# SyncE's wait ahead of the conv stage's weight loads: gather 60 in place of gather 62

## The chip, the cores and the metric

The kernel runs on the 8 cores of one Trainium2 chip. Every core computes 32 of the 256 tokens by itself, with its own copy of all weights, and no core waits for another. The metric is the device time of the slowest core in microseconds (us); lower is better. A change of under about 1% can't be told from none in single runs of this kernel.

## The reference

Two layers over a residual stream of 256 tokens by 1024 channels. The first has gated spatial mixing beside latent attention, the second a Conformer convolution (first pointwise product `pw1` with a gated unit, causal convolution of width 31, RMSNorm, SiLU, second pointwise product `pw2`). Behind each stands a PEER layer: product keys pick 16 of 16,384 experts for each token and head, and the experts' rows are fetched and used:

```
q = (xb @ w_q).reshape(T, PEER_HEADS, 2, PEER_HALF)
s = jnp.einsum('thcd,chnd->thcn', q, sub_keys)
...
act = jax.nn.gelu(jnp.einsum('thkd,td->thk', expert_u[idx], xb))
return jnp.einsum('thk,thkd->td', gate * act, expert_v[idx])
```

## The kernel before

A core works on a window of 62 tokens in the first layer (its own 32 and 30 ahead of them that the convolution needs) and on its 32 in the second. Four stages follow one another: the mixing layer, PEER layer 0, "the middle" (the conv stage and the queries of PEER layer 1), and PEER layer 1.

**Gathers.** PEER layer 0 has 4 steps of 16 gathers, numbered 0 to 63; layer 1 has 2 steps, gathers 64 to 95. A gather (L470, GpSimd, an indirect DMA) fetches up to 128 rows of 8 KB, one expert's u and v each, into one of eight buffers `uv` in `sb_arena`, one row to a partition. In layer 0 the last gather of each step (15, 31, 47, 63) has two tokens in place of four, and so 64 rows, into partitions 0 to 63 (`gather_rows`). Gather n waits until TensorE has used the buffer's last content (`uv_used`). When a gather has landed (`uv_landed`), VectorE takes its dot products (L1206), ScalarE makes the gated activations (L957, L964), and TensorE adds up the value rows (L627). Gather 60 lands in buffer 4, gather 62 in buffer 6.

**Weights.** Every other weight comes in slabs of 128 partitions by at most 4 KB, through a ring of 21 slots (`sb_ring`), issued by SyncE (SP) in the order of one list (`slab_plan`). Of the list, slabs 45 to 60 are `pw1`, 61 to 68 are `pw2`, 69 to 84 are `w_q1`. Slab n waits for its slot (`slab_used` at n-20). Slabs 53 to 56, the third quarter of `pw1`, are not SyncE's: GpSimd loads them with one DMA of 2 MB (L487) that it issues behind gather 63. SyncE issues slabs up to 52 during the first queries, and then, ahead of slab 57, waits for a late gather of layer 0 before it goes on. Behind that wait, in order, are slabs 57 to 60, slab 61's place in the list with the second set of keys (1 MB, L397, which also waits until layer 0's scores are done), and slabs 61 to 65. Their slots were left free by the first layer's queries. From slab 66 on each waits until TensorE has used up a slab of `pw1`.

**Around the change.** The DMA queues: q0 holds what GpSimd issues (gathers and the 2 MB load), q1 what SyncE issues. After gather 63, TensorE's sums are copied and turned, VectorE adds them to the residual stream (L1256, L1097), and the first `pw1` block starts (L522). `pw1` is used in four blocks of four slabs (slabs 45 to 48, 49 to 52, 53 to 56, 57 to 60), then come the convolution on VectorE and GpSimd, `pw2`, and `w_q1` in two blocks of eight slabs. Layer 1's first gathers wait for the indices of its first step, which VectorE's search for the best keys ends.

Of the kernel before, what the change touches and what calls it, by code (L numbers as in the profile page):

```python
# [70 lines left out]
STEPS = [PH // s for s in SIDE]  # L71
PER_GATHER = [P // (TOPK * s) for s in SIDE]
GROUPS = 16
# [58 lines left out]
def build(nc, t):  # L132
    plan, first = slab_plan()
    ctx = ExitStack()
    with ctx:
# [5 lines left out]
        def S(name):  # L141
            if name not in sems:
                sems[name] = ctx.enter_context(nc.semaphore(name))
            return sems[name]
# [152 lines left out]
        def slab_src(name, k):  # L297
            if name == "w_in_lat":
                return t["w_in"][0, k * P:(k + 1) * P, 2 * GH * GD:INW]
            if name in ("w_in_gm", "w_in_gm2"):  # L300
                k += GM_FIRST if name == "w_in_gm2" else 0
                return t["w_in"][0, k * P:(k + 1) * P, 0:2 * GH * GD]
            if name == "w_uq":
                return t["mla_w_uq"][0, k * P:(k + 1) * P, :]
            if name == "w_ukv":
                return t["mla_w_ukv"][0, k * P:(k + 1) * P, :]
            return t[name][k]
# [5 lines left out]
        def by_pool(n):  # L313

            return 0 <= n - first["pw1"] - PW1_EARLY < POOL_SLABS
# [20 lines left out]
        def by_tile(v, name, tokens):  # L336

            _, _, slots, width, _ = BLOCKS[name]
            return v[:, 0:width // P * P].rearrange("p (c t k) -> p t c k", t=P // slots, k=slots)[:, :, :, 0:tokens]
# [30 lines left out]
        @block.sync  # L370
        def _(sp):
            sp.dma_start(gains[:, :], t["gains"]).then_inc(S("in_gains"), 16)
            for n, (name, k, width) in enumerate(plan):
                if n == first["pw1"] + PW1_EARLY + POOL_SLABS:

                    g = GROUPS * STEPS[0] - 2
                    sp.wait_ge(S(f"uv_landed{g % UV}"), 16 * (g // UV + 1))
                if by_pool(n):
                    continue
                if n >= RING:  # L380

                    sp.wait_ge(S("slab_used"), n - RING + 1)
                if n in X_CUTS[:-1]:

                    to = X_CUTS[X_CUTS.index(n) + 1]
                    sp.dma_start(x_all[:, n:to, :], t["xT"][:, n:to, :]).then_inc(S(f"in_x{n}"), 16)
                sp.dma_start(ring[:, n % RING, 0:width], slab_src(name, k)).then_inc(S(f"slab_landed{n % RING}"), 16)
                if n == first["w_in_lat"] + KC - 1:
                    sp.dma_start(consts[:, :], t["consts"]).then_inc(S("in_const"), 16)
                if n == first["w_ukv"] + KVCH - 1:  # L390
                    sp.dma_start(gm_w, t["gm_w"]).then_inc(S("in_gmw"), 16)
                if n == first["w_out"]:
                    sp.dma_start(keys[:, :, :], t["keys0"]).then_inc(S("in_keys"), 16)
                if n == first["pw2"]:

                    sp.wait_ge(S("scored"), STEPS[0])
                    sp.dma_start(keys[:, :, :], t["keys1"]).then_inc(S("in_keys"), 16)  # L397
            sp.wait_ge(S("y_added"), 2)
            sp.dma_start(t["out"], x_own[:, :, :]).then_inc(S("stored"), 16)
            sp.wait_ge(S("stored"), 16)  # L400
# [108 lines left out]
        def multiply(pe, name, b, src, chunks):  # L509

            at, _, slots, width, span = BLOCKS[name]
            blk = at + b
            if chunks[0] == 0 and blk >= 2:

                pe.wait_ge(S("block_copied"), blk - 1)
            for k in chunks:
                pos = (KC * b + k) * span
                for n in range(pos // SLAB, -(-(pos + span) // SLAB)):
                    slab_ready(pe, first[name] + n)
                for tile in range(P // slots):  # L520
                    n, col = divmod(pos + tile * width, SLAB)
                    a = pe.matmul(bank[4 + blk % 2][tile * slots:(tile + 1) * slots, 0:width], src[:, k, 0:slots],  # L522
                                  slab(name, n)[:, col:col + width], start=k == 0, stop=k == KC - 1)
                if (pos + span) % SLAB == 0:
                    a.then_inc(S("slab_used"), max(1, span // SLAB))
# [1047 lines left out]
```

## Time and profile before

| | us |
|---|---|
| median of 3 runs | 471.97 |
| lowest, highest | 469.87, 473.47 |
| the profiled execution: time of the run | 471.31 |
| the profiled execution: span of the slowest core (core 0) | 469.5 |
| spans of the other cores | 461.5 to 468.8 |
| TensorE busy | 343.4 (73%) |
| VectorE busy | 236.9 (50%) |
| ScalarE, GpSimd busy | 133.9 (29%), 116.3 (25%) |
| moved by DMA | 145.92 MB, mean 311 GB/s |

The span runs from the first to the last instruction of a core; the run's time has some 1.8 us around it. Busy shares are averages over the four stages. The chain of waits that ended last is 41% DMA, 31% TensorE and 15% VectorE; nearly all of its DMA part is gathers. All rows below are of core 0, the slowest.

### The profile page before, as it was taken

How to read it: one execution, taken by the hardware profiler on the slowest of the kernel's cores; microseconds unless marked ns; L12 is line 12 of the kernel's file. 1: busy time of each engine (PE TensorE's matmuls, PEld its weight loads, DVE VectorE, ACT ScalarE, POOL GpSimd, SP SyncE). 2: the span in 40 equal slices, each digit the busy share in tenths (PEclk: the TensorE clock that was granted, in tenths of full speed). 3: DMA queues.
4: the chain of work that ended last, by engine and by line, in shares of the span. 5: the costliest groups of instructions: out<-in, count | busy, mean ns of one | idle time of the engine just before them, and what ended most of it. 6: DMA issues, size and time to landing. Idle time of an engine off the chain costs nothing.

```text
span 469.5 us, 5073 instructions; the slowest of 8 cores (461.5 to 469.5 us)
## 1 busy us (share of the span) xinstructions
PE 343.4 (73%) x1733; PEld 114.2 (24%) x1733; DVE 236.9 (50%) x613; ACT 133.9 (29%) x361; POOL 116.3 (25%) x179
## 2 busy tenths in 40 slices
PE   6999788486797795677578768598865287566664
PEld 3434444351121111111101112255633011110110
DVE  1553642835945773378434343349354397434442
ACT  2153442643412141114211111144241424211111
POOL 2221000161334233232323230006104333423200
PEclk9999999978769758777966577889895555955555
DMA  7999999999999999999999999999972999999992
GB/s 192 284 329 339 330 328 326 329 342 316 337 344 305 331 339 343 281 345 339 340 282 336 336 341 296 315 316 341 340 234 87 304 325 342 341 339 343 339 336 120
DMA packets 27403, 145.92 MB, mean 311 GB/s; under 512 B 3184, under 2 KB 3568, under 8 KB 15088
## 3 DMA queue, kind: packets, MB, share of 16 engines
q0 software_dynamic: 14128, 100.67, 65.1%
q1 hardware_dynamic: 13248, 44.92, 29.4%
q8 instruction: 14, 0.23, 0.2%
q14 instruction: 13, 0.11, 0.1%
HBM read 145.44 MB, written 0.13 MB: 310 GB/s over the span
## 4 chain that ended last, share of the span: by engine, by line
DMA 41%; PE 31%; DVE 15%; ACT 7%; issue 5%; POOL 0%; SPq 0%; DVEq 0%; POOLq 0%; ACTq 0%
DMA sb_arena<-uv,sb_idx 40%; PE wide L522 8%; PE bank L627 7%; DVE sb_junk L1206 5%; PE bank L686 2%; PE wide L617 2%; PE bank L688 1%; DVE sb_arena L1441 1%; PE bank L703 1%; DMA sb_ring<-w_in 1%; ACT sb_wv L964 1%; PE bank L500 1%; PE wide L545 1%; DVE sb_arena L359 1%; PE bank L742 1%
## 5 line engine op out<-in xcount | busy, mean ns | idle before, releaser
L1206 DVE SCALAR_TENSOR_TENSOR sb_junk<-wide,sb_arena 128x1024 bf16<-128x1024 f32 x96 | 117.6, 1224 | 140.9 <-DMA sb_arena<-uv,sb_idx 105.3
L627 PE MATMUL bank<-sb_arena,sb_wv 128*64 128x512 f32 (+1 forms) x512 | 127.1, 713 | 81.1 <-ACT sb_wv L964 79.2
L470 POOL DMA_INDIRECT sb_arena<-uv,sb_idx x96 | 92.2, 960 | 251.0 <-PE bank L627 164.6
L617 PE MATMUL wide<-sb_stack,sb_sel 96*128 96x512 bf16 x192 | 80.1, 513 | 6.3 <-issue 6.3
L957 ACT ACTIVATE sb_acts<-sb_dots 128x1 f32<-128x1 f32 x96 | 19.5, 203 | 202.9 <-DVE sb_junk L1206 202.8
L627 PEld LDWEIGHTS bank<-sb_arena,sb_wv 128*64 128x64 f32 (+1 forms) x512 | 21.8, 152 | 148.6 <-ACT sb_wv L964 142.7
L522 PE MATMUL wide<-sb_ring,sb_h_win 128*64 128x256 f32 (+1 forms) x384 | 42.2, 414 | 6.0 <-ACT sb_stack L911 2.3
L617 PEld LDWEIGHTS wide<-sb_stack,sb_sel 96*128 96x128 bf16 x192 | 12.6, 107 | 97.7 <-issue 83.0
L964 ACT ACTIVATE sb_wv<-sb_gate_w,sb_acts 128x4 f32<-128x4 f32 x96 | 28.5, 297 | 3.2
L522 PEld LDWEIGHTS wide<-sb_ring,sb_h_win 128*64 128x64 f32 (+1 forms) x384 | 22.7, 138 | 20.6 <-issue 4.4
L359 POOL TENSOR_TENSOR sb_arena<-sb_arena,sb_consts 128x992 f32<-128x992 f32 x3 | 6.5, 2164 | 39.9 <-DVEq L1446 39.9
L1239 DVE TENSOR_TENSOR sb_arena<-sb_arena,sb_stack 64x1024 f32<-64x1024 f32 (+1 forms) x6 | 7.2, 1219 | 13.5 <-ACT sb_stack L911 12.4
L500 PE MATMUL bank<-sb_warm_rows,sb_ones 128*128 128x256 f32 x40 | 13.2, 459 | 0.0
L686 PE MATMUL bank<-sb_ring,sb_arena 128*128 128x288 f32 x32 | 11.3, 482 | 1.2 <-DMA sb_ring<-w_in 1.2
L1268 DVE TENSOR_SCALAR sb_arena<-sb_arena,sb_gains 128x256 f32<-128x256 f32 x8 | 2.9, 395 | 14.2 <-DMA sb_arena<-xT 14.2
L1441 DVE TENSOR_REDUCE sb_arena<-sb_arena 128x32 f32<-128x992 f32 x8 | 9.2, 1183 | 0.6
L500 PEld LDWEIGHTS bank<-sb_warm_rows,sb_ones 128*128 128x128 f32 x40 | 8.7, 233 | 3.2 <-issue 1.9
L598 PE MATMUL bank<-sb_consts,sb_scratch 128*128 128x16 f32 x12 | 3.0, 327 | 8.6 <-DVE sb_scratch L1189 8.6
L545 PE MATMUL wide<-sb_ident,sb_block_out 128*128 128x128 f32 x26 | 5.7, 309 | 4.7 <-ACT sb_block_out L869 4.1
L957 ACT ACT_TABLE_LOAD x6 | 7.7, 1283 | 4.1 <-DVE sb_junk L1206 4.1
L703 PE MATMUL bank<-sb_ring,sb_arena 128*128 128x512 f32 x16 | 8.8, 632 | 0.0
L1206 DVE DVE_READ_ACCUMULATOR sb_junk<-wide,sb_arena 128x1 f32 x96 | 8.0, 83 | 0.0
(246 smaller groups left out, 334.2 us busy)
## 6 DMA issues: line engine op xcount, KB each, us to landing
sb_ring<-w_q SPq DMA_DIRECT2D x32, 512.0 KB, 18.6
sb_ring<-pw SPq DMA_DIRECT2D x20, 512.0 KB, 17.9
sb_ring<-w_in SPq DMA_DIRECT2D x8, 512.0 KB, 16.7
sb_ring<-w_out SPq DMA_DIRECT2D x8, 512.0 KB, 20.4
sb_ring<-w_in SPq DMA_DIRECT2D x8, 336.0 KB, 7.9
sb_keys<-keys SPq DMA_DIRECT2D x2, 1024.0 KB, 18.8
sb_ring<-pw POOLq DMA_DIRECT2D x1, 2048.0 KB, 32.0
sb_arena<-uv,sb_idx POOLq DMA_INDIRECT x96, 20.6
```

The source lines that it names most:

```text
L359: return engine.tensor_tensor(conv_tile(c), windows, taps[:, c, :].unsqueeze(1).broadcast_to([P, OWN, TAPS]), ALU.mult)
L470: pool.indirect_dma_start(uv[n % UV][0:r, :], None, t[f"uv{layer}"], bass.IndirectOffsetOnAxis(ap=idx[0:r, sg, q:q + 1], axis=0)).then_inc ...
L500: pe.matmul(bank[where][:, 0:256], ones[:, :], warm_rows[:, :], start=True, stop=True)
L522: a = pe.matmul(bank[4 + blk % 2][tile * slots:(tile + 1) * slots, 0:width], src[:, k, 0:slots], slab(name, n)[:, col:col + width], start= ...
L617: a = pe.matmul(wide[n % 2][:, cols], sel[layer][:, col * P:(col + 1) * P], stack[which][:, cols], start=True, stop=True)
L627: a = pe.matmul(bank[0][tile * slots:(tile + 1) * slots, 0:width], wv[:, n % WV, at:at + slots], uv[n % UV][:, D + width * tile:D + width ...
L686: pe.matmul(bank[blk][:, 0:KVRANK + ROPE], h_all[:, k, blk * P:(blk + 1) * P], slab("w_in_lat", k)[:, QRANK:LAT], start=k == 0, stop=k == ...
L703: pe.matmul(bank[3][:, :], h_all[:, k, 0:P], wide_v, start=k == 0, stop=k == KC - 1)
L957: act.activation(acts[:, n:n + 1], dots[:, n:n + 1], ACT.Gelu_apprx_tanh).then_inc(S("gelued"), 1)
L964: act.activation(wv[:, n % WV, PAD:PAD + COLS], gate_w[:, sg % 2, COLS * q:COLS * (q + 1)], ACT.Copy, scale=acts[:, n:n + 1]).then_inc(S(" ...
L1206: dve.scalar_tensor_tensor(out=junk[:, :], in0=wide[n % 2][:, :], scalar=1.0, in1=uv[n % UV][:, 0:D], op0=ALU.mult, op1=ALU.mult, accum_ou ...
L1441: dve.tensor_reduce(conv_acc[:, c, :], conv_tile(c), AX.X, ALU.add).then_inc(S("conv_out"), 1)
```

## The change

SyncE's wait ahead of slab 57 is for the landing of gather 60 (buffer 4) in place of gather 62 (buffer 6). Nothing else differs: the same DMAs in the same order on each queue, the same buffers, the same number of instructions.

```diff
             for n, (name, k, width) in enumerate(plan):
                 if n == first["pw1"] + PW1_EARLY + POOL_SLABS:
 
-                    g = GROUPS * STEPS[0] - 2
+                    g = GROUPS * STEPS[0] - 4
                     sp.wait_ge(S(f"uv_landed{g % UV}"), 16 * (g // UV + 1))
                 if by_pool(n):
                     continue
```

## Rows read from the trace of the kernel before

**Rows 1.** The page's second part: GB/s in 40 slices of 11.7 us.
```profile
GB/s 192 284 329 339 330 328 326 329 342 316 337 344 305 331 339 343 281 345 339 340 282 336 336 341 296 315 316 341 340 234 87 304 325 342 341 339 343 339 336 120
```

**Rows 2.** Chain of waits, 289 to 307: start us, us, what.
```profile
276.48 23.63 DMA sb_arena<-uv,sb_idx
300.14 1.25 DVE sb_junk L1206 x2
...
306.95 0.69 PE wide L522
```

**Rows 3.** Waits of SP's queue: us in total, times, longest us.
```profile
SPq L387 <- DMA sb_arena<-uv,sb_idx: 213.7, 1, 213.7
...
SPq L387 <- PE wide L522: 32.7, 22, 6.1
```

**Rows 4.** Timeline of SP, 290 to 340: start us, us, what it issues.
```profile
297.51 2.23 SPq L387 DMA_DIRECT2D sb_ring<-pw  x5
299.79 0.54 SPq L397 DMA_DIRECT2D sb_keys<-keys  x1
300.38 10.36 SPq L387 DMA_DIRECT2D sb_ring<-pw  x7
```

**Rows 5.** Timeline of DVE: products of gathers 60 to 63, idle before and its releaser bracketed.
```profile
289.17 1.23 DVE L1206 SCALAR_TENSOR_TENSOR sb_junk<-wide,sb_arena 128x1024 bf16<-128x1024 f32 x1 [2.00 <-DMA sb_arena<-uv,sb_idx]
...
293.75 1.22 DVE L1206 SCALAR_TENSOR_TENSOR sb_junk<-wide,sb_arena 128x1024 bf16<-128x1024 f32 x1 [3.35 <-DMA sb_arena<-uv,sb_idx]
...
297.52 1.22 DVE L1206 SCALAR_TENSOR_TENSOR sb_junk<-wide,sb_arena 128x1024 bf16<-128x1024 f32 x1 [2.54 <-DMA sb_arena<-uv,sb_idx]
...
300.14 1.23 DVE L1206 SCALAR_TENSOR_TENSOR sb_junk<-wide,sb_arena 128x1024 bf16<-128x1024 f32 x1 [1.39 <-DMA sb_arena<-uv,sb_idx]
```

**Rows 6.** Engines by stretch; the last two numbers are DMA share and GB/s.
```profile
142.00:144.00 2.00, 1.60 (x10) 0.31 (x6) 1.68 (x3) 0.50 (x2) 1.40 (x3) 1.00 1.07 168
144.00:146.00 2.00, 2.00 (x11) 0.37 (x8) 0.33 (x3) 0.50 (x2) 0.96 (x1) 1.00 1.00 188
265.00:289.00 24.00, 19.44 (x50) 3.60 (x48) 8.93 (x16) 4.00 (x16) 5.47 (x6) 0.67 0.98 338
289.00:300.00 11.00, 6.30 (x28) 2.46 (x26) 3.70 (x6) 1.50 (x6) 0.00 (x0) 1.00 1.01 248
300.00:345.00 45.00, 39.69 (x344) 24.48 (x340) 23.97 (x38) 16.85 (x37) 11.15 (x11) 0.89 1.00 339
```

**Rows 7.** DMA queues, 297 to 300.2: packets, MB, share of 16 engines.
```profile
q0 software_dynamic: 198, 0.83, 98.5%
q1 hardware_dynamic: 1, 0.00, 0.3%
```

**Rows 8.** DMA queues, 300 to 302.
```profile
q0 software_dynamic: 124, 0.46, 57.4%
q1 hardware_dynamic: 89, 0.35, 43.4%
```

**Rows 9.** DMA queues, 302 to 309.
```profile
q1 hardware_dynamic: 569, 2.16, 91.0%
q0 software_dynamic: 48, 0.18, 7.4%
```

**Rows 10.** Timeline of POOL: its 2 MB load; and DMA issues, size and us to landing.
```profile
277.40 0.83 POOL L487 DMA_DIRECT2D sb_ring<-pw  x1
...
sb_ring<-pw POOLq DMA_DIRECT2D x1, 2048.0 KB, 32.0
```

**Rows 11.** Timeline of PE in the middle, idle before and its releaser bracketed.
```profile
316.49 3.67 PE L522 MATMUL wide<-sb_ring,sb_h_win 128*64 128x256 f32 x32
...
349.14 0.64 PE L522 MATMUL wide<-sb_ring,sb_h_win 128*32 128x256 f32 x8 [1.31 <-DMA sb_ring<-w_q]
350.32 0.64 PE L522 MATMUL wide<-sb_ring,sb_h_win 128*32 128x256 f32 x8 [0.54 <-DMA sb_ring<-w_q]
...
356.76 0.61 PE L598 MATMUL bank<-sb_consts,sb_scratch 128*128 128x16 f32 x2 [5.80 <-DVE sb_scratch L1189]
```

## Prediction

> **What bounds the kernel now.** I read the GB/s line of the page first. Through layer 0's gathers it stays near 330 to 345 and has four dips, four slices apart, to 305, 281, 282 and 296 [rows 1]: the DMA engines are the bound there, and something slows them at every sixteenth gather. The chain of waits around 300 says the same of one place: it rests on gather 63 from its issue at 276.48 until it has landed 23.63 us later, then runs through VectorE's product at 300.14, the sums and the residual stream, and reaches the first `pw1` block at 306.95 [rows 2]. So whatever lands gather 63 later moves the whole middle, and with it layer 1's gathers and the end, one for one, unless something downstream has room to give it back.
>
> SyncE's queue has one wait on a gather, of 213.7 us [rows 3]; this is the edited one, and it ends when gather 62 has landed, at 297.51, with five slab loads, the 1 MB of keys and more slabs issued at once behind it [rows 4]. The waits of VectorE's products give the landings of the last gathers: 60 at 289.17, 61 at 293.75, 62 at 297.52, 63 at 300.14 [rows 5].
>
> **What the change moves.** Nothing is added or removed. SyncE is released at 289.17 in place of 297.51, 8.3 us earlier. What moves forward are nine slabs (57 to 65) of 0.5 MB and the keys of 1 MB, some 5.5 MB on queue q1. On SyncE only slabs 66 and later stand behind them, and those wait for TensorE's use of `pw1` [rows 3], so they move only with the middle. No engine but SyncE passes the edited wait.
>
> *When the first rows arrive.* SyncE issued at 297.51, and up to 300.2 q1 had moved one packet [rows 4, 7]: 2.6 us from issue to bytes. So in the new kernel the loads begin to move at 289.2 + 2.6 = 291.8.
>
> *What is left of the gathers then.* A full gather is 128 rows over 16 engines, 8 rows on each; gather 63 is 4 rows on each. At 291.8 the last engine still has some of 61: 293.75 - 291.8 is 1.95 of the 4.58 us between the landings of 60 and 61 [rows 5], so 3 rows of 8. With 62 and 63 that makes 3 + 8 + 4 = 15 rows ahead of gather 63's landing.
>
> *What a load costs them.* Until gather 63 has landed, q0 now shares its engines with q1. Where the two met, from 300 to 302, q0 moved 124 packets and q1 89, in 57.4% and 43.4% of the engines' time [rows 8]: neither shuts the other out, and they come near to taking turns. I take one load row of 4 KB between two gather rows. At the 339 GB/s of 300 to 345 [rows 6], 21.2 on each of 16 engines, such a row takes 4096 B / 21.2 GB/s = 0.193 us. So 15 x 0.193 = 2.9 us later for gather 63.
>
> The bounds of this term. Below: the stretch 289 to 300 runs at 248 GB/s with a full DMA share, between stretches at 338 and 339 [rows 6]; 11 us x 91 GB/s, 1.0 MB, is missing. If the loads fill just what is missing, gather 63 loses nothing: 0. Below zero I see no way, as more traffic can't land a gather earlier. Above: turns of equal bytes, two load rows to a gather row, 30 x 0.193 = 5.8. I take 2.9, since rows 8 lie near one for one.
>
> What slows that stretch bears on which end is nearer. The half gather 15 shows the same without any load near: 168 and 188 GB/s at a full DMA share from 142 to 146 [rows 6], and the four dips of rows 1 lie one step of 16 gathers apart. So it is the 64-row gathers, which write partitions 0 to 63, and the engines are held, not idle, while it lasts. The Trainium skill says (page "SBUF — State Buffer", section "Door 1: The DMA port swizzle") that partitions 0 to 63 reach only half of the memory's DMA ports. By it, load rows for the other half could pass during gather 63's four rows for nothing; 11 rows would count, 2.1 us, and the sum would be 473.4. The measured half rate agrees with the rule; no row before shows two queues in such a stretch.
>
> *What the earlier loads bring.* `pw1`'s last quarter, `pw2`, the keys and the first of `w_q1` land earlier. Does anyone wait for them? In the middle TensorE waits for a weight at 349.14 and 350.32, 1.31 and 0.54 us; but then it stands idle 5.80 us until VectorE's search of the keys lets it go on at 356.76 [rows 11]. So the 1.85 us that earlier slabs can save lie beneath that wait: 0 on the path. If VectorE's search did not cover them they would be worth 1.85.
>
> *GpSimd's 2 MB load.* It shares q0 behind gather 63, landed at 277.40 + 32.0 = 309.4 and is first used at 316.49 [rows 10, 11], 7.1 us of room. From 300.1 it took 9.3 us, with the loads beside it. Under turns its 32 rows on an engine, each with a load row, take 64 x 0.193 = 12.4 from gather 63's landing, 3.1 more. The use moves by 2.9 along with the landing, so 4.0 of room remain: 0. Without that room the third `pw1` block would be the next to wait.
>
> **Sum.** +2.9 on the path, nothing back. The profiled run took 471.31 (span 469.5 and 1.8 around it), so 471.31 + 2.9 = 474.2. The median of the runs shown, 471.97, lies 0.7 above the profiled run, the runs spread from 469.87 to 473.47; against the median it is 0.5% slower, which one comparison can hardly tell from nothing: about 1%, 4.7 us, is what a measurement can tell.
>
> **Rivals.**
> - *The loads fit into the slow stretch.* For it: 1.0 MB of rate is missing there, and once q1 joins, at 300, the total rises over the 248 GB/s (q0 and q1 move 0.81 MB in 2 us, 403 GB/s [rows 8]). Against it: the DMA share is already full from 289 to 300 [rows 6], so an engine that takes a load row lets a gather row wait. Time: 471.3 to 472.3. Chance 0.25.
> - *The loads take more than their turn.* Place: the same 15 rows; it decides from two load rows to a gather row on. For it: from 302 to 309 q0 moved only 48 packets against q1's 569 [rows 9], though the 2 MB load was not done until 309.4. Against it: those may be the last rows on few engines, and rows 8 show near equal turns. Price 5.8: 477.1. Were the gathers held until the whole burst is through, 5.5 MB at 339 GB/s, it would be 16 us and 487. Chance 0.18, of which 0.04 beyond 480.
> - *Faster.* The freed 1.85 us at 349 to 350 reach the path on the core that is last, and the gathers lose nothing. Against it: VectorE's 5.80 us cover it [rows 11]. Time 471.31 - 1.85 = 469.5. Chance 0.04.
> - *Nothing moves.* If slab 57 waited for its slot or for the keys' condition, SyncE would stand there all the same. Its list of waits has none such ahead of the burst [rows 3, 4]. Time 471.3; chance 0.01.
>
> The forecast itself, +1 to +4.7, has the remaining 0.52.
>
> **How the numbers follow.** 474.2 is the likeliest case. The range must take in the rival that loses nothing, 471.3, less 1.0 for the runs' spread below the profiled run: 470.3; and the equal bytes, 477.1, with 0.5 of spread: 477.6. Left out are the further starving, the 1.85 gain and larger noise, under 2 in 10. Faster by over 1% than the median, below 467.3, no case reaches but by chance: 0.03. Slower by over 1%, above 476.7, is the second rival, 0.18, and the upper edge of the forecast: 0.20. Within 1%: 0.77.
>
> **What would show it.** SyncE's burst should start at gather 60's landing, near 289, and q1 move its first bytes 2.6 us later. The landing of gather 61 should move little (3 rows, 0.6 us), 62 by some 2.1, 63 by 2.9; the gaps between the products of 61, 62 and 63 tell it. From 292 to 302 the GB/s should lie well above 248. The `pw1` block should start at 306.95 + 2.9, with no wait for GpSimd's load at the third block, and the waits at 349 and 350 should shrink or go, without moving the index product at 356.76 except by the 2.9. The forecast is wrong if gather 63 lands as before (the first rival), over 5 us later (the second), or if it lands later and the end does not move, which would mean room downstream that I have not seen.

## The result and the profile after

The changed kernel takes 473.71 us (median of 17 runs) against 471.97 us before (17 runs): ratio 1.0041, 95% interval 1.0022 to 1.0060, or 1.9 us longer (1.0 to 2.8). The medians take in all runs, the ratio only those in the faster of the chip's two states. The profiled run took 471.74 us, its slowest core 469.9 us. The forecast was 474.2; the way and the place were right, and one term of the sum, what the load rows cost the gathers, was too big. The nearness of 474.2 and 473.7 is in part luck: 474.2 starts from the profiled run of the kernel before, 471.31, and from its median the same 2.9 us would have given 474.9.

SyncE's timeline on core 0 of the changed kernel, in the columns of [rows 4]:

```profile
289.51 2.50 SPq L387 DMA_DIRECT2D sb_ring<-pw  x5
292.05 0.64 SPq L397 DMA_DIRECT2D sb_keys<-keys  x1
292.74 18.61 SPq L387 DMA_DIRECT2D sb_ring<-pw  x7
```

The burst starts at gather 60's landing, 8.0 us earlier than in [rows 4]. The DMA queues of core 0 between 289.5 and 293.7 (first line), and between 293.7 and 296:

```profile
q0 software_dynamic: 196, 1.34, 102.4%
...
q0 software_dynamic: 72, 0.32, 58.3%
q1 hardware_dynamic: 54, 0.22, 38.2%
```

In the first stretch q1 moves nothing (it has no line); the loads' first bytes come 4.2 us after SyncE's issue, not 2.6. Then both queues share the engines. The products of gathers 60 to 63 on VectorE, as in [rows 5]:

```profile
289.51 1.23 DVE L1206 SCALAR_TENSOR_TENSOR sb_junk<-wide,sb_arena 128x1024 bf16<-128x1024 f32 x1 [1.78 <-DMA sb_arena<-uv,sb_idx]
293.87 1.22 DVE L1206 SCALAR_TENSOR_TENSOR sb_junk<-wide,sb_arena 128x1024 bf16<-128x1024 f32 x1 [3.13 <-DMA sb_arena<-uv,sb_idx]
298.45 1.22 DVE L1206 SCALAR_TENSOR_TENSOR sb_junk<-wide,sb_arena 128x1024 bf16<-128x1024 f32 x1 [3.35 <-DMA sb_arena<-uv,sb_idx]
301.20 1.22 DVE L1206 SCALAR_TENSOR_TENSOR sb_junk<-wide,sb_arena 128x1024 bf16<-128x1024 f32 x1 [1.52 <-DMA sb_arena<-uv,sb_idx]
```

From the first to the last it is 11.7 us on this core, 10.97 in [rows 5]. One core is a rough reading, so from here on I use the mean of the eight cores, and two profiles of either kernel: product 63 comes 10.9 and 10.7 us after product 60 before (10.8), 12.1 and 11.7 after (11.9). Gather 63 lands 1.1 us later.

TensorE in the middle, as in [rows 11]: the third `pw1` block, then the product of the indices.

```profile
316.94 3.67 PE L522 MATMUL wide<-sb_ring,sb_h_win 128*64 128x256 f32 x32
...
356.41 0.61 PE L598 MATMUL bank<-sb_consts,sb_scratch 128*128 128x16 f32 x2 [7.92 <-DVE sb_scratch L1189]
```

The two stops for `w_q` at 349.14 and 350.32 of [rows 11] are gone, and the wait for VectorE's key search has grown from 5.80 to 7.92 us. The product of the indices itself comes 0.35 us earlier than in [rows 11], though gather 63 landed 1.06 us later on this core; the forecast had it move with the landing. So the stretch from the first `pw1` product to it, 48.40 us, is 1.4 shorter. Engines in that stretch (the third number from the end is the granted clock, a mean over its two levels with 1.00 for 2.4 GHz), core 0 of the kernel before, core 0 of the changed one, and core 4 of the kernel before; then core 4's three stops for `w_q`:

```profile
306.95:356.76 49.81, 38.17 (x386) 23.83 (x386) 30.49 (x78) 19.20 (x40) 11.15 (x11) 0.91 0.83 280
```

```profile
308.01:356.41 48.40, 35.96 (x386) 22.43 (x386) 30.49 (x78) 19.18 (x40) 11.13 (x11) 0.95 0.80 278
```

```profile
308.05:356.43 48.38, 36.43 (x386) 22.18 (x386) 30.46 (x78) 19.19 (x40) 11.15 (x11) 0.95 0.85 289
```

```profile
347.43 0.64 PE L522 MATMUL wide<-sb_ring,sb_h_win 128*32 128x256 f32 x8 [0.35 <-DMA sb_ring<-w_q]
349.00 0.64 PE L522 MATMUL wide<-sb_ring,sb_h_win 128*32 128x256 f32 x8 [0.94 <-DMA sb_ring<-w_q]
350.31 0.64 PE L522 MATMUL wide<-sb_ring,sb_h_win 128*32 128x256 f32 x8 [0.68 <-DMA sb_ring<-w_q]
```

At a granted clock of 0.95, core 4 takes the same 48.4 us with 2.0 us of stops as core 0 of the changed kernel without any. So what earlier slabs saved does lie under the wait for VectorE, as forecast, and the 1.4 us go with core 0's clock, 0.91 before and 0.95 after. GpSimd's 2 MB load, issued at 279.48, landed 33.2 us later,

```profile
279.48 0.82 POOL L487 DMA_DIRECT2D sb_ring<-pw  x1
...
sb_ring<-pw POOLq DMA_DIRECT2D x1, 2048.0 KB, 33.2
```

at 312.7, 4.2 us ahead of its use at 316.94.

### The profile page after: what moved, and what is told of

It is laid out like the page before. It is cut to its first block, busy times and chain, and to the rows that moved or that the text cites. A ratio compares the mean times of both kernels' runs of the same rounds, so it can differ in the third digit from the quotient of the medians.

```text
span 469.9 us, 5073 instructions; the slowest of 8 cores (459.9 to 469.9 us)
## 1 busy us (share of the span) xinstructions
PE 341.6 (73%) x1733; PEld 114.3 (24%) x1733; DVE 236.6 (50%) x613; ACT 133.8 (28%) x361; POOL 116.0 (25%) x179
## 4 chain that ended last, share of the span: by engine, by line
DMA 40%; PE 31%; DVE 15%; ACT 7%; issue 5%; another core or an unknown queue 1%; POOL 0%; SPq 0%; DVEq 0%; POOLq 0%; ACTq 0%
DMA sb_arena<-uv,sb_idx 39%; PE wide L522 8%; PE bank L627 7%; DVE sb_junk L1206 5%; PE bank L686 2%; PE wide L617 2%; DMA sb_ring<-w_in 2%; PE bank L688 1%; DVE sb_arena L1441 1%; ACT sb_wv L964 1%; PE bank L703 1%; PE bank L500 1%; PE bank L576 1%; PE wide L545 1%; ACT L890 1%
## 5 line engine op out<-in xcount | busy, mean ns | idle before, releaser
L617 PEld LDWEIGHTS wide<-sb_stack,sb_sel 96*128 96x128 bf16 x192 | 12.7, 107 | 96.4 <-issue 78.5
L500 PE MATMUL bank<-sb_warm_rows,sb_ones 128*128 128x256 f32 x40 | 12.6, 443 | 0.0
L598 PE MATMUL bank<-sb_consts,sb_scratch 128*128 128x16 f32 x12 | 3.2, 346 | 10.9 <-DVE sb_scratch L1189 10.9
L686 PEld LDWEIGHTS bank<-sb_ring,sb_arena 128*128 128x128 f32 x32 | 6.3, 220 | 9.8 <-issue 8.0
## 6 DMA issues: line engine op xcount, KB each, us to landing
sb_ring<-w_in SPq DMA_DIRECT2D x8, 512.0 KB, 15.4
```

The lines of the kernel that those rows point to most:

```text
L500: pe.matmul(bank[where][:, 0:256], ones[:, :], warm_rows[:, :], start=True, stop=True)
L617: a = pe.matmul(wide[n % 2][:, cols], sel[layer][:, col * P:(col + 1) * P], stack[which][:, cols], start=True, stop=True)
L686: pe.matmul(bank[blk][:, 0:KVRANK + ROPE], h_all[:, k, blk * P:(blk + 1) * P], slab("w_in_lat", k)[:, QRANK:LAT], start=k == 0, stop=k == ...
```

## The experiments

Theory A was the prediction's: a load row that joins costs the gathers still queued a turn of 0.193 us each. The rivals: A' (0.10 us a row everywhere), D (full price in a normal stretch of gathers, little in the slow stretch that the 64-row gather 63 makes), E (the loads only fill what the slow stretch leaves unused), and F (they were cheap in the changed kernel since they push back GpSimd's 2 MB load, or for another reason at the tail of the queue). Each kernel was compared with the kernel before on the same chip. In the table, "56 to 60" and "60 to 63" are the times between the starts of those products, GB/s and q1's MB belong to 60 to 63, all as means of the eight cores of one profiled execution.

| kernel | time, ratio to before (95%) | 56 to 60 | 60 to 63 | GB/s | q1 MB |
|---|---|---|---|---|---|
| before | | 12.7 | 10.9 | 272 | 0 |
| before, again | | 12.8 | 10.7 | 258 | 0.03 |
| after (wait 60) | 1.0041 (1.0022 to 1.0060) | 12.3 | 12.1 | 292 | 0.98 |
| after, again | 473.39 against 472.56 (two runs) | 12.3 | 11.7 | 291 | 0.94 |
| wait 63 | 1.0003 (0.9962 to 1.0044) | 12.2 | 10.4 | 273 | 0 |
| wait 58 | 1.0109 (1.0047 to 1.0172) | 13.2 | 13.9 | 300 | 1.67 |
| wait 56 | 1.0177 (1.0133 to 1.0222) | 16.6 | 13.8 | 307 | 1.94 |
| two slabs at 56, rest at 62 | 1.0094 (1.0057 to 1.0132) | 15.4 | 10.3 | 277 | 0.05 |
| full gathers, wait 62 | 0.9991 (0.9949 to 1.0032) | 12.7 | 9.6 | 329 | 0 |
| full gathers, wait 60 | 1.0056 (1.0018 to 1.0094) | 12.5 | 12.2 | 326 | 1.05 |
| no 2 MB load, wait 62 | 1.0039 (0.9992 to 1.0085) | 12.2 | 9.3 | 155 | 0.04 |
| no 2 MB load, wait 61 | 0.9981 (0.9951 to 1.0012) | 12.6 | 10.3 | 240 | 1.19 |
| split gathers, wait 62 | 0.9928 (0.9879 to 0.9977) | 12.7 | 9.9 | 286 | 0.04 |
| split gathers, wait 60 | 0.9964 (0.9929 to 0.9999) | 12.6 | 11.1 | 306 | 1.00 |

**Later: the wait for gather 63.**

```diff
-                    g = GROUPS * STEPS[0] - 2
+                    g = GROUPS * STEPS[0] - 1
```

> SyncE waits for gather 63, one gather later than before; the loads begin some 2.6 us later and meet only the tail of GpSimd's 2 MB load. Theory A (a load row that joins costs each gather row still queued a turn, and earlier or later loads are worth nothing in themselves, as VectorE's key search covers them): no gather row is left to delay, the 12 of the changed kernel are gone, so the time is that of before within 0.2% (ratio 0.998 to 1.002), products 60 to 63 lie 10.9 us apart as before (mean of the cores), and TensorE's waits for w_q near 349 us grow by about 2 us under a wait for VectorE of 5 to 6 us. Rival B (earlier loads are worth something downstream, and the changed kernel lost more at the gathers than it shows): the time rises by up to 2 us, ratio 1.004. Rival C (what the change costs comes from somewhere else than the gathers): no ordering between this and before is foreseen.

The time is that of before, within 0.4%. The gap of 10.4 us is within 0.5 of the two profiles of before, so hardly anything was gained at the gathers: with the wait for 62 the loads arrive when 63 has landed anyway. The probe was weaker than meant: SyncE issued 1.8 us later after gather 60, but the first bytes came only 0.6 and 1.6 us later than in the two profiles of before. TensorE's stops for slabs didn't grow by 2 us (1.3 in the mean up to the product of the indices, 1.8 and 1.5 before). Rival B's 1.004 lies at the edge of the interval, so this run neither bears B out nor rules it out.

**Earlier: the waits for gathers 58 and 56.** The same line with -6 and -8.

> SyncE waits for gather 58. The loads begin about 4.3 us after its landing, as in the changed kernel after gather 60, with some 28 gather rows left on the last engine in place of 12. Theory A, one 4 KB turn of 0.193 us a row: products 56 to 63 grow from 23.6 us (before) by 5.4 us, time about 477. Theory A' (as measured in the changed kernel, 1.2 us for 12 rows, 0.10 a row everywhere): 2.8 us, 474.8. Theory D (full price in the normal stretch, next to nothing in the slow one of gather 63): 1.2 for the last 12 rows and 16 x 0.193 = 3.1 for the rest, 4.3 us, 476.3. Rival E (the loads fill only what the slow stretch leaves unused): no more than the changed kernel, 1.2 us and 473.5.

> SyncE waits for gather 56. About 42 gather rows are left on the last engine when the loads begin. Theory A: 8.1 us more between products 56 and 63 than the 23.6 of before, time near 480. Theory A': 4.2 us, 476. Theory D: 1.2 + 30 x 0.193 = 7.0 us, 479. Rival E: 1.2 us, 473.5. Under each of A, A' and D the steps from this to the wait for 58 and to the wait for 60 are equal per gather.

From product 56 to 63 it is 27.1 and 30.4 us, 3.5 and 6.8 more than the 23.6 of before. Those 23.6 are from other chips. On the chip of these runs the kernel with the wait for 63, whose gathers meet no load either, has 22.6 (12.2 and 10.4), and against it they are 4.4 and 7.8 more. D foresaw 4.3 and 7.0, A 5.4 and 8.1, A' 2.8 and 4.2: A' is too small against the same chip, and D and A are not told apart here. The growth from the wait for 58 to that for 56 is 3.4 us, from 60 to 58 2.7; 16 turns of 0.193 us are 3.1. What one load byte costs in a normal stretch is seen best between products 58 and 60. Engines by stretch (the last two numbers are DMA share and GB/s) and the queues of that stretch, core 0, first of the kernel before, then of the wait for 56:

```profile
282.80:289.20 6.40, 5.99 (x17) 1.54 (x16) 2.47 (x5) 1.00 (x4) 0.00 (x0) 0.61 0.99 335
q0 software_dynamic: 294, 2.15, 98.9%
```

```profile
282.70:292.90 10.20, 6.63 (x16) 2.10 (x16) 2.50 (x5) 1.00 (x4) 0.00 (x0) 0.62 1.00 331
q0 software_dynamic: 311, 2.23, 68.0%
q1 hardware_dynamic: 312, 1.15, 31.8%
```

The rate is the same with and without the loads, and the two gathers take 3.8 us longer for 1.15 MB, which at 331 GB/s is 3.5: the full price. In the mean of the cores it is 3.0 us for 1.07 MB. The packets of the two queues are one to one, 311 and 312; without the small ones under 512 B they are 272 rows of 8 KB and 281 of 4 KB. So an engine that has both seems to take a row of each in turn, though the counts are sums over the engines. That is the step which [rows 8] only suggested. Rival E falls here.

**Two slabs early.** SyncE's wait is doubled: gather 56 ahead of slab 57, gather 62 ahead of slab 59.

```diff
-                if n == first["pw1"] + PW1_EARLY + POOL_SLABS:
+                late = n - (first["pw1"] + PW1_EARLY + POOL_SLABS)
+                if late in (0, 2):
 
-                    g = GROUPS * STEPS[0] - 2
+                    g = GROUPS * STEPS[0] - (2 if late else 8)
```

> SyncE issues two slabs (57 and 58, 16 load rows of 4 KB on each engine) when gather 56 has landed and the rest when gather 62 has, as before. The two slabs pass within the normal stretch, ahead of the half gather. Theory A and D: 16 x 0.193 = 3.1 us between products 56 and 63, time near 475; the bytes that go ahead of the gathers cost just their own transfer. Theory A': 1.6 us, 473.6. Rival E: 0.

Products 56 to 60 lie 15.4 us apart, 2.7 more than before, and 60 to 63 10.3, as before or 0.5 less: 2.1 for the two slabs in all, between A' and D. Against the wait for 63 on the same chip it is 3.1 and nothing (15.4 for 12.2, 10.3 for 10.4), which is the 16 turns of 0.193 us that A and D foresaw. The time rose by 1.0094, 4.4 us (2.7 to 6.2). With the waits for 60, 58 and 56 too the time rose by more than the landing: 1.9, 5.1 and 8.3 us against 1.1, 4.4 and 7.8. None of these landings lies outside the interval of its time, but all miss the same way, and why stays open.

**Full gathers.** The slow stretch is taken away: all four 64-row gathers of layer 0 fetch 128 rows. The added rows belong to unused slots.

```diff
-TOKENS = [WIN, OWN]
+TOKENS = [SLOT, OWN]
```

> The kernel before, with all four half gathers of layer 0 (15, 31, 47, 63) made full: 128 rows in place of 64, the added rows belong to the two unused slots of the window and change nothing that is kept. 2 MB more are moved. If the slow stretch is made by 64 rows in half of the partitions, it goes away: near 330 to 340 GB/s from gather 60 to 63, the three gathers 9.3 to 10 us apart in place of 10.9, and the added bytes (6.2 us at 339 GB/s) are paid back in part: time 471 to 477. If GpSimd's 2 MB load makes it, the stretch stays slow and gather 63 comes 1.5 us later still.

> The changed kernel with the same four gathers made full; to be read against the run with full gathers and the wait for gather 62. Theory D (the load rows cost little in the changed kernel since the slow stretch of the half gather 63 has rate to spare, 272 to 292 GB/s there): with no slow stretch each of about 16 rows pays its 0.193 us, products 60 to 63 are 3.1 us further apart than with the wait for 62, and the time 3 us longer. Rival F (they cost little because what they push back is GpSimd's load, or for another reason at the tail of the queue): 1.2 us again. Rival E: 0.

Core 0, from product 60 to 63, engines and queues, with the wait for 62 and then for 60:

```profile
286.70:296.00 9.30, 5.50 (x24) 1.96 (x22) 3.70 (x6) 1.50 (x6) 0.00 (x0) 1.00 0.98 339
q0 software_dynamic: 541, 3.15, 97.6%
```

```profile
288.60:301.10 12.50, 6.32 (x26) 2.25 (x24) 3.68 (x7) 1.50 (x6) 0.00 (x0) 1.00 0.99 334
q0 software_dynamic: 495, 3.06, 73.7%
q1 hardware_dynamic: 301, 1.12, 25.2%
```

With full gathers the last stretch runs at 339 GB/s where [rows 6] have 248: the 64-row gather made it slow, GpSimd's 2 MB load stands in both. And there the early loads cost what the prediction said: in the means 12.2 less 9.6, 2.6 us for 1.05 MB, with no change of the rate (329 and 326); the time goes from 0.9991 to 1.0056, 3.1 us (either ratio is known to some 0.4%, 1.9 us). With the half gather the same change cost 1.1 us at the landing. Gather 63 has 8 rows on an engine here and 4 there, so some 16 rows pay in place of some 12: 0.16 us a row against 0.09. D's forecast holds and F's 1.2 us does not. But full gathers change two more things along with the rate. Only 31 rows of GpSimd's load are pushed back out of this stretch (164 to 134 in the mean, counted by packet size), where it was 98 in the first profile of the changed kernel, so F's reason keeps a share. And the engines stay closer together: half of gather 63's 16 parts (its semaphore is raised 16 times) had landed 1.6 us ahead of the last one, in the kernel before some 4 to 5 us ahead. That the price hangs on the 64-row gather is shown; by which of the three is not.

A by-product: 2 MB more were moved in the same time (0.9991, interval 0.9949 to 1.0032). A gather of 64 rows cost about as much as one of 128.

**No 2 MB load.** SyncE loads slabs 53 to 56 too, behind its wait.

```diff
-POOL_SLABS = 4
+POOL_SLABS = 0
...
-                    pool.dma_start(ring[:, at:at + POOL_SLABS, :], t["pw1"][PW1_EARLY:PW1_EARLY + POOL_SLABS].rearrange("k p c -> p k c")
-                                   ).then_inc(S("slabs_pooled"), 16)
```

> The kernel before, with slabs 53 to 56 loaded by SyncE behind its wait for gather 62 in place of GpSimd's one 2 MB load behind gather 63. If that load takes engine time from the last gather rows, products 60 to 63 come closer than 10.9 us, 9.5 to 10.5, and the time falls by up to 1 us. If not, 10.9 and no change in time: slab 56 is first needed some 16 us after gather 63 and has room. From 294 us on engines that have finished gather 63 stand idle until SyncE's loads begin, so the GB/s from 60 to 63 falls below 272.

> No 2 MB load of GpSimd's (SyncE loads those slabs), and SyncE waits for gather 61. Without that load and with the wait for 62, gather 63 landed 1.6 us earlier than before (9.3 in place of 10.9 after gather 60) but the first w_q1 slabs came late and TensorE waited for them ahead of the key search. With the loads released some 4 us earlier they join when about 8 gather rows are left: 0.5 to 1.5 us at the gathers, and the waits for w_q in the first block go. If late loads were what lost the gain there: products 60 to 63 at 9.8 to 10.8 us and the time 0 to 1.5 us under before. If they were not, the time stays at the 1.004 measured without the load or above.

Gather 63 comes 1.5 us earlier (9.3 for 10.8), so that load does take engine time from the last gathers. But the time is no better. TensorE's timeline on core 7 without the load, ahead of the key search:

```profile
345.24 0.64 PE L513 MATMUL wide<-sb_ring,sb_h_win 128*32 128x256 f32 x8 [0.99 <-DMA sb_ring<-w_q]
346.56 0.64 PE L513 MATMUL wide<-sb_ring,sb_h_win 128*32 128x256 f32 x8 [0.65 <-DMA sb_ring<-w_q]
349.17 0.64 PE L513 MATMUL wide<-sb_ring,sb_h_win 128*32 128x256 f32 x8 [1.96 <-DMA sb_ring<-w_q]
```

In this kernel engines stand idle until SyncE's burst (a DMA share of 0.58 and 155 GB/s from 60 to 63). Up to product 63 it has moved 0.04 MB of slabs behind the wait, where GpSimd's load had moved 1.3 and 1.5 MB of them in the two profiles of before: some 4 us at 339 GB/s. TensorE's stops for slabs of over 0.3 us, from the first `pw1` product to the product of the indices, are 3.7 us in the mean of the cores, against 1.8 and 1.5 before, and with the wait for 61 still 2.9.

That they lengthen the middle shows on cores of like clock. Where the granted clock of that stretch was 0.95 or more, the twelve such cores in the profiles of before and of the changed kernel take 48.4 to 48.7 us, with stops of up to 2.7 us in all. Without the load, four such cores have stops of 3.7 to 4.5 us and take 49.3 to 51.5; the one with 2.2 us of stops takes 48.4. So the room in the middle is small: stops of up to 2.7 us are covered, those of 3.7 are not. From product 63 to 64 it is 73.9 us in place of 72.5, but that sum alone says little: the second profile of the changed kernel has 74.3 with almost no stops, four of its cores being at a granted clock of 0.77 or 0.78 in that stretch. With the wait for 61 the gap is 10.3 and the time 0.9981, with 1 in the interval. That the late slabs ate the whole gain the times are too near to prove.

**Split gathers.** Each 64-row gather goes as two of 32, to partitions 0 to 31 and 64 to 95.

```diff
-                        pool.indirect_dma_start(uv[n % UV][0:r, :], None, t[f"uv{layer}"],
-                                                bass.IndirectOffsetOnAxis(ap=idx[0:r, sg, q:q + 1], axis=0)
+                        parts = [(0, r, idx[0:r, sg, q:q + 1])]
+                        if r < P:
+                            parts = [(0, 32, idx[0:32, sg, q:q + 1]), (64, 96, idx_half[0:32, sg:sg + 1])]
+                        for lo, hi, at in parts:
+                            pool.indirect_dma_start(uv[n % UV][lo:hi, :], None, t[f"uv{layer}"],
+                                                    bass.IndirectOffsetOnAxis(ap=at, axis=0)
...
+            place = _np.array(PLACE if per == 4 else range(per))
-            masks.append(((slot % per)[:, None] == pair // side)
+            masks.append((place[slot % per][:, None] == pair // side)
```

> The kernel before, with each of the four half gathers issued as two of 32 rows, into partitions 0 to 31 and 64 to 95 in place of 0 to 63 (the tokens' places among the partitions, the masks, and one small copy of indices on ScalarE for each step change along). The same 64 rows. If it is the half of the partitions that makes the stretch slow, it goes: the four gathers take 4 rows of 0.39 us, 1.6 us, where 3.1 us or more went, about 1.5 us saved each; products 60 to 63 come 8 to 9.5 us apart in place of 10.9, the kernel 4 to 6 us shorter, 466 to 468. If it is something else in a 64-row gather, nothing changes but GpSimd's extra issues, off the path: 472.

> The same with the wait for gather 60. Theory D (the load rows were cheap in the changed kernel because of the slow stretch): now each of some 14 rows ahead of gather 63 pays about 0.16 to 0.19 us as with the full gathers: products 60 to 63 2.2 to 2.7 us further apart than with the wait for 62, the time 2 to 3 us longer. Rival F (cheap for another reason): 1.2 us or less.

With the wait for 62 the split kernel is faster than before: 0.9928, 3.4 us (1.1 to 5.8). Core 0 between products 60 and 63, the split kernel and the kernel before on that chip:

```profile
290.90:301.00 10.10, 6.05 (x28) 2.40 (x26) 3.72 (x7) 1.50 (x6) 0.00 (x0) 1.00 1.00 293
```

```profile
291.10:301.90 10.80, 7.39 (x26) 2.72 (x25) 3.74 (x7) 1.50 (x6) 0.00 (x0) 0.82 1.01 248
```

The stretch is faster, but not at the 339 GB/s of the full gathers, and the gain at gather 63 is 0.8 us in the means (9.9 for 10.7), not the 1.5 expected. With the wait for 60 the gap grows by 1.2 us (11.1) and the rate from 286 to 306 GB/s: some of the slow stretch was still there to take part of the loads, so this pair is as in the half gather's case and can't test D.

**The changed kernel and the kernel before once more.**

> The changed kernel once more, for the spread of the readings between profiles: products 60 to 63 again 12.1 us apart (mean of the cores), 1.2 more than in the kernel before, with 0.5 either way.

> The kernel before once more, for the spread of the readings between profiles: products 60 to 63 10.4 to 10.9 us apart (mean of the cores), 272 GB/s between them.

Two profiles of one kernel differ by 0.4 us and less in the mean gap, so its 1.1 us stand clear of that, though not by much: the four pairings give 0.8 to 1.3.

## Why the prediction was right, and where it missed

- *Place and way.* Gather 63 lands later and the time rises, clear of noise and by no less than the landing, so nothing downstream gave it back. A single profile can't show that: with the granted clock the stretch from the first `pw1` product to the product of the indices ranges from 48.4 us (at 0.95) to 53 (at 0.78). The waits for 58, 60 and 62 put the time in the order of the landing.
- *When the loads join.* "2.6 us from issue to bytes" missed: 4.2 us on core 0, 4.3 in the mean. The engines were deep in gather rows when the burst was issued; in [rows 7] they were at GpSimd's shorter rows (198 packets for 0.83 MB, 4 KB each). That this is the reason is a reading. So on the last engine some 12 gather rows were left, not 15.
- *How many load rows pass.* The forecast's 15 rows on 16 engines are 0.98 MB; q1 moved 0.98 and 0.94 MB before product 63. That the count agrees although the start was later is in part chance: engines that had finished gather 63 took load rows too.
- *What they cost.* This is the term that was mis-sized: 2.9 us forecast, 1.1 at the landing (the time says 1.9, interval 1.0 to 2.8). Of the 0.96 MB, some 0.35 pushed back rows of q0 that nobody waits for: q0 moved 2.85 MB between 60 and 63 before and 2.50 after. Counted by packet size in the first profile of each, the 8 KB gather rows are the same, 201 and 199, and GpSimd's 4 KB rows are 320 and 222: 98 fewer, 0.40 MB (the second profiles have 146 and 189 gather rows, so this share is rough). The other 0.61 MB came on top, at a rate that rose from 265 to 292 GB/s: (2.85 + 0.61) / 0.292 = 11.8 us in place of 2.85 / 0.265 = 10.8. That is a balance of bytes and no mechanism, as the last of the gather's 16 parts sets the landing. The first rival, loads that fit into the slow stretch, had a share in the outcome: with the slow stretch away the price is 2.6 us. The case that the prediction worked out beside its sum, full price for the rows ahead of gather 63's own four and nothing for those, comes nearest: with some 12 rows left it is 8 turns of 0.193, 1.5 us, an estimate from these rows.
- *The steps of the landing.* Foreseen +0.6, +2.1 and +2.9 for 61, 62 and 63; with the first profile of each, +0.1, +0.5 and +1.2, with the second -0.8, +0.3 and +1.0; at 61 two profiles of before differ by 0.8, so nothing can be read there.
- *Earlier loads are worth nothing on the path.* As forecast: the stops for `w_q` went, the wait for VectorE grew, and at equal clock the product of the indices comes equally long after the first `pw1` product. The room in the other direction is small, less than the some 4 us by which the slabs fell back without GpSimd's load; the prediction had not asked for it.
- *GpSimd's load.* Forecast 4.0 us of room left, 4.2 measured, but by luck: the landing moved by 3.3 us and not by 6.0, the use by 0.45 and not by 2.9.
- *What makes the stretch slow.* The prediction's reading, the 64-row gathers and not the 2 MB load, is shown by the full gathers (329 GB/s). The rule of the Trainium skill (page "SBUF — State Buffer", section "Door 1: The DMA port swizzle"), that partitions 0 to 63 reach half of the DMA ports, agrees with the half rate of [rows 6] and with the full gathers. Rows for both halves, in two gathers of 32, brought 286 GB/s and not 329. Each of the two still writes one half, which may be why; that was not tried.

## What to carry to other kernels

When two DMA queues meet on busy engines, count rows, not requests: each row that joined took about its own transfer time from the rows already queued (16 rows 3.1 us), and what matters is whether the rows it displaces are ones that somebody waits for. Release bulk loads when the last critical rows are through, and check the other end too, since here slabs some 4 us later were late for the next stage. A gather that fills half of the partitions can take as long as a full one, so look for dips in the GB/s line at a steady spacing.

## What was not expected of the hardware

- A 64-row gather cost about as much time as a 128-row one: 2 MB more in the four gathers left the time at 0.9991, and the rate there rose from 258 to 272 up to 329 GB/s.
- A burst issued at gather 60's landing, with 8 KB rows ahead of it, showed its first bytes 4.3 and 4.4 us later (means of the cores in two profiles); one issued at gather 62's, when most rows in flight were of 4 KB, 2.9 and 1.9.
- A gather's 16 parts land far apart on busy engines: half of gather 63's were there some 4 to 5 us ahead of the last in the kernel before, 1.6 us with full gathers.
